# Norm of the ten rotated heads: squares split into a high and a low part, summed in the products' format

## The diff under test

The rotated heads now take the form that the other normed heads have: the square is split into a high part, by a copy on ScalarE, and a low part, by a subtraction on GpSimd, and the sum over the channels is two fp32r matmuls with ones instead of one float32 matmul. The pieces move by one step (the first chunk from step 4 to 5, the second from 5 to 6; the third stays at 6). ScalarE's wait for the head before moves from the logarithm to the copy. The subtractions are woven into GpSimd's list between its multiplies and its transfers.

```diff
-                put(KT * (t + 1) + 4 + c, "ones", t, c)
+                put(KT * (t + 1) + min(5 + c, 6), "ones", t, c)
...
+WIDE_END = max(slot for slot in SHARES if any(name == "wide" for name, _, _ in SHARES[slot]))
...
             @block.gpsimd
             def _(e):
+                def square_low(n):
+                    e.wait_ge(S.rope_square_high, n + 1)
+                    e.tensor_tensor(sq_lo[:, :], sq[:, :], sq_hi[:, :].bitcast(F32), ALU.subtract).then_inc(S.rope_square_low, 1)
+
+                lows = iter(range(len(ropes)))
                 for i in range(NT):
                     z = i % 2
+                    if ropes[0] + 1 == DECAY_AT + i:
+                        square_low(next(lows))
                     e.wait_ge(dc_landed[z], 80 * (i // 2) + 80)
                     e.wait_ge(S.ex_ready, i + 1)
                     e.tensor_tensor(exb[:, z], em[:, z], rf[:, z, :, 1, :], ALU.mult).then_inc(S.exb_ready, 1)
+                square_low(next(lows))
                 for z in range(2):
                     e.wait_ge(dc_stored[z], 64 * (NT // 2))
                 for d in range(2):
                     e.dma_start(mats[d][:, :, :], a_all[d, 0:WIDE]).then_inc(S.solve_landed, 16)
+                for t in ropes[2:]:
+                    if t + 1 <= WIDE_END:
+                        square_low(next(lows))
                 e.wait_ge(S.wide_done, 1)
                 for d in range(2):
                     e.dma_start(u_all[d, 0:WIDE], mats[d][:, :, :]).then_inc(S.u_stored, 16)
                     e.dma_start(rest[d], io["c_unit_rows"].rearrange("p (r c) -> p r c", c=CH)).then_inc(S.unit_landed, 16)
+                if WIDE_END + 2 in ropes or WIDE_END + 1 in ropes:
+                    square_low(next(lows))
                 e.wait_ge(S.u_stored, 32)
                 for d in range(2):
                     for q in range(SPLIT):
                         e.dma_start(mats[d][q * REST:(q + 1) * REST, :, :], a_all[d, WIDE:]).then_inc(S.rest_landed, 16)
+                for n in lows:
+                    square_low(n)
                 e.wait_ge(S.rest_done, 1)
...
                 def ones(t, c):
                     n0, n1 = CHUNKS[c]
+                    e.wait_ge(S.ones_ready, 1)
                     if kind_of(t) == "qk":
-                        e.wait_ge(S.ones_ready, 1)
                         e.wait_ge(S.square_low, qks.index(t) + 1)
-                        e.matmul(aux(u_of("ones", t, c))[:, 0:n1 - n0], ones_r[:, :], sq_hi[:, n0:n1], start=True, stop=False)
-                        return e.matmul(aux(u_of("ones", t, c))[:, 0:n1 - n0], ones_r[:, :], sq_lo[:, n0:n1], start=False, stop=True)
-                    acc_is_taken(e, t)
-                    return e.matmul(aux(u_of("ones", t, c))[:, 0:n1 - n0], ct["ones"], sq[:, n0:n1], start=True, stop=True)
+                    else:
+                        e.wait_ge(S.rope_square_low, ropes.index(t) + 1)
+                    e.matmul(aux(u_of("ones", t, c))[:, 0:n1 - n0], ones_r[:, :], sq_hi[:, n0:n1], start=True, stop=False)
+                    return e.matmul(aux(u_of("ones", t, c))[:, 0:n1 - n0], ones_r[:, :], sq_lo[:, n0:n1], start=False, stop=True)
...
                     e.activation(sq[:, :], acc_all(core, t % 2), ACT.Square).then_inc(acc_free[t % 2], 1)
+                    acc_is_taken(e, t)
+                    if n == 0:
+                        e.wait_ge(S.ready, len(qks))
+                    else:
+                        e.wait_ge(S.rope_scaled, n)
+                    e.activation(sq_hi[:, :], sq[:, :], ACT.Copy).then_inc(S.rope_square_high, 1)
...
-                            if c == 0 and kind_of(n) == "rope" and ropes.index(n) > 0:
-                                e.wait_ge(S.rope_scaled, ropes.index(n))
```

More of the change, by code:

```diff
@@ L426, in phase_proj @@
              "rows_exp", "rows_stored", "tables_landed", "off_landed", "diff_done", "em_ready", "ex_ready", "exb_ready",
-             "rope_rooted", "rope_steps", "rope_scaled", "rope_hi", "rope_lo",
+             "rope_square_high", "rope_square_low", "rope_rooted", "rope_steps", "rope_scaled", "rope_hi", "rope_lo",
              "first_landed", "first_zeroed", "solve_landed", "rest_landed", "unit_landed", "solve_steps", "wide_done", "rest_done", "u_stored")
```

## The computation

```python
def rms_norm(x, gain):
    y = xf * lax.rsqrt(jnp.mean(xf * xf, axis=-1, keepdims=True) + NORM_EPS)
    return (y * gain.astype(jnp.float32)).astype(x.dtype)
...
    u = rms_norm(h, norm_mix)
    proj = u @ w_in
...
    aq = apply_axial_rope(rms_norm(at_q.reshape(bsz, n, ATT_HEADS, HEAD_DIM), q_norm), ang)
    ak = apply_axial_rope(rms_norm(at_k.reshape(bsz, n, ATT_KV_HEADS, HEAD_DIM), k_norm), ang)
```

## Where the time went without the edit

| what | value |
|---|---|
| time, median of 3 (lowest, highest) | 2881.76 us (2877.56, 2882.58) |
| the profiled execution's own time; its span | 2878.17 us; 2876.4 us |
| busy in the span: PE, DVE, ACT, POOL | 96%, 55%, 33%, 11% |
| rotated heads' square (L746), 128x1280, each | 1,228 ns |
| high part of the other heads' squares (L823, ScalarE), 128x1280, each | 1,274 ns |
| low part of the other heads' squares (L889, VectorE), 128x1280, each | 1,493 ns |
| GpSimd multiply in the phase (L620), 128x1024, each | 2,408 ns |
| first solve: begins; ends; second solve ends | 459.4; 707.2; 874.3 us |

### Its profile

The page is one execution under the profiler, slowest core; times in us unless marked ns, Lnnn a source line. Parts: engine busy times, 40 slices in busy tenths (PEclk is TensorE's granted clock), DMA queues, the critical chain, the costliest instruction groups (busy, mean ns, idle before and its releaser), DMA issues.

```text
span 2876.4 us, 39024 instructions
## 1 busy us (share of the span) xinstructions
PE 2773.5 (96%) x16295; PEld 2369.1 (82%) x16295; DVE 1590.8 (55%) x2228; ACT 937.8 (33%) x1250; POOL 330.3 (11%) x428
## 2 busy tenths in 40 slices
PE   6999999999997998999999999999999999999998
PEld 5788888878786998888888888888888888888787
DVE  4667647998595665777745243343343344334732
ACT  5785443114342444444422022211111111111411
POOL 0000110000006884000052002000000000000300
PEclk9999999999998999999999999999999999999999
DMA  6137975224747776111086321111111111111111
GB/s 208 50 102 183 237 203 190 83 73 137 209 123 231 221 224 201 42 37 38 1 286 233 131 83 37 37 37 39 42 38 37 37 37 37 37 37 52 42 55 54
DMA packets 295694, 300.85 MB, mean 105 GB/s; under 512 B 53638, under 2 KB 248784, under 8 KB 294752
## 3 DMA queue, kind: packets, MB, share of 16 engines
q1 hardware_dynamic: 287728, 262.12, 30.3%
q0 software_dynamic: 7648, 35.72, 3.8%
q10 hardware_dynamic: 144, 0.52, 0.1%
HBM read 206.32 MB, written 85.44 MB: 101 GB/s over the span
## 4 chain that ended last, share of the span: by engine, by line
PE 43%; DVE 4%; ACT 2%; DMA 1%; issue 0%; POOL 0%; POOLq 0%; SPq 0%; ACTq 0%
PE psum L1786 42%; DVE tail_h L2066 1%; DVE tail_g L2112 1%; DVE tail_mid_lo L2115 1%; ACT tail_g L1962 1%; ACT tail_mid_hi L1966 1%; DVE x_lo L2050 1%; DMA tail_h<-z_silu 0%; PE psum L1854 0%; PE psum L1804 0%; DVE w_lo L185 0%; DMA dn_gated<-tail_h 0%; DMA x_lo<-dn_gated 0%; DMA w_stage<-in_w_ple_dram 0%; PE psum L1810 0%
## 5 line engine op out<-in xcount | busy, mean ns | idle before, releaser
L176 ACT ACTIVATE w_hi<-w_stage 128x1024 fp32r<-128x1024 f32 x149 | 157.5, 1057 | 902.5 <-PE psum L1786 875.9
L1786 PE MATMUL psum<-x_hi,w_hi 128*128 128x512 f32 (+1 forms) x1536 | 387.0, 360 | 9.3 <-issue 4.7
L1786 PE MATMUL psum<-x_lo,w_hi 128*128 128x512 f32 (+1 forms) x1536 | 384.4, 359 | 0.0
L1786 PE MATMUL psum<-x_hi,w_lo 128*128 128x512 f32 (+1 forms) x1536 | 383.7, 358 | 0.0
L722 PE MATMUL psum<-u_hi,w_hi 128*128 128x512 f32 (+1 forms) x1272 | 334.0, 371 | 14.1 <-DVE w_lo L185 8.7
L2066 DVE TENSOR_TENSOR tail_h<-tail_h,psum 128x1280 f32<-128x1280 f32 x136 | 202.0, 1487 | 248.5 <-PE psum L1786 248.5
L722 PE MATMUL psum<-u_lo,w_hi 128*128 128x512 f32 (+1 forms) x1272 | 319.0, 359 | 0.0
L722 PE MATMUL psum<-u_hi,w_lo 128*128 128x512 f32 (+1 forms) x1272 | 318.0, 358 | 0.0
L1786 PEld LDWEIGHTS psum<-x_hi,w_hi 128*128 128x128 f32 x1536 | 255.7, 188 | 54.8 <-issue 10.4
L1786 PEld LDWEIGHTS psum<-x_hi,w_lo 128*128 128x128 f32 x1536 | 255.9, 188 | 45.6
L1786 PEld LDWEIGHTS psum<-x_lo,w_hi 128*128 128x128 f32 x1536 | 255.8, 188 | 45.7
(11 more groups left out here) (232 smaller groups left out, 3708.9 us busy)
## 6 DMA issues: line engine op xcount, KB each, us to landing
w_stage<-in_w_in_dram SPq DMA_DIRECT2D x53, 512.0 KB, 5.0
w_stage<-in_w_up_dram SPq DMA_DIRECT2D x32, 512.0 KB, 4.0
w_stage<-in_w_down_dram SPq DMA_DIRECT2D x32, 512.0 KB, 3.8
dc_rows<-rows_gc_beta SPq DMA_DIRECT2D x40, 256.0 KB, 6.1
gates<-pj_out SPq DMA_DIRECT2D x16, 640.0 KB, 4.8
dn_o<-st_ob SPq DMA_DIRECT2D x80, 128.0 KB, 2.7
at_q_in<-at_qk SPq DMA_DIRECT2D x8, 1280.0 KB, 6.1
tail_g<-gates SPq DMA_DIRECT2D x16, 640.0 KB, 6.3
```

What stands on the lines that cost most here:

```text
L176: e.activation(self.hi[:, J % 2, :] if out is None else out, src, ACT.Copy).then_inc(self.high_done, 1)
L1786: ins = e.matmul(acc_chunk(core, t % 2, c), wt[:, k, cols], x(k)[:, n0:n1], start=(k == 0 and n == 0), stop=(k == n_k - 1 and n == 2))
```

## A guess before measuring

VectorE was taken to pace most of the projection phase from 480 us. Gaining 4.4 us in three early heads, less 1 for ScalarE's copy and 2 for the late reload, gave about 1.5 us faster: 2880 us, range 2873 to 2888.

## Timing with the edit

Run time stayed within half a per cent, up by 0.39%.

The changed kernel takes 2891.26 us (median of 7, 2888.22 to 2899.8) against 2881.03 us (median of 7); the ratio is 1.0039, 95% interval 1.0029 to 1.005. The forecast was 2880 us, range 2873 to 2888, no measurable change.

A forecast was written before the change was run, and what follows sets the result against it.

The forecast's parts named there:

- VectorE paces the phase from 480 to 706 us and from 760 us to the end of the solve: Projection phase, 390 to 880 us: VectorE sets the pace there, busy 39.45 us of a sample 40; TensorE, also full, runs beside it.
- VectorE's work there is unchanged: Other seven heads, after the solve starts at 459 us: VectorE's work stays the same, so TensorE's saving only gives it slack.
- GpSimd's 3 us: Subtraction added on GpSimd for each head: some 3 us, from its 2.41 us for 1,024 columns.
- Contention with VectorE as the strongest way to slower, 2889 us: Solve: GpSimd's contention with VectorE and the whole 5 us reload delay both land there, giving 2889 us; slower overall 0.22.
- The reload about 5 us late, costing some 2 us: Reload for the second solve, issued before at 725.24 us: goes out about 5 us later behind a subtraction; VectorE loses roughly 2 us.
- TensorE saves 1.45 us a head: Sums with ones on TensorE: 2.63 us a head replaced by two passes of 1.18 us, 14.5 us saved for ten heads.
- 4.4 - 1 - 2: Whole forecast: 4.4 us gained in early heads, 1 us returned by ScalarE's copy, 2 us lost to the late reload; about 1.5 us faster.
- Only the first three heads gain: Heads before the solve starts at 459 us: only there does TensorE pace the tiles, a gain of 4.4 us.
- the 1 us that the forecast put down for ScalarE's copy: Early heads: a 1.27 us copy ahead of the next weight's high part, which VectorE awaits, returns perhaps 1 us.

## Review

### Why the prediction was wrong

The main cause: GpSimd's subtraction of two SBUF tiles stops VectorE's operations whose two inputs also lie in SBUF. In the trace VectorE was busy 1613.5 us after the change against 1590.8 us before, with the same 2,228 instructions, and a pair of multiplies of the triangular solve that took 2.06 us took 4.78 us. With fills of about the same length in the subtraction's place, which write but read nothing and leave the low part out, the ratio to the kernel before fell from 1.0039 to 0.9986 (0.9976 to 0.9995), and VectorE was busy 1590.1 us. The Trainium skill, page "SBUF — State Buffer", section "SBUF: two separate sides", has VectorE and GpSimd share one pair of ports under an exclusive lock held for a whole instruction, taken by a VectorE instruction with two SBUF inputs only against a GpSimd instruction that reads SBUF; the pairs of 4.78 us beside the subtraction and of 2.06 us beside the fills agree.

The stop was there to be read in the trace of the kernel before, where GpSimd multiplies two SBUF tiles beside VectorE's weight split:

```profile
265.35 2.39 POOL L620 TENSOR_TENSOR dc_exb<-dc_em,dc_rows 128x1024 f32<-128x1024 f32 x1 [259.83 <-ACT dc_em L844]
266.73 2.09 DVE L185 TENSOR_TENSOR w_lo<-w_stage,w_hi 128x1024 fp32r<-128x1024 f32 x1
```

The split took 2.09 us instead of 1.22, and it did so five times between 266 and 335 us.

Point by point:

- *VectorE paces the phase from 480 to 706 us and from 760 us to the end of the solve.* Right, and it is what made the loss visible. VectorE is as full there as before, 98% and 96%, and the two parts of the solve are longer, 254.7 us for 247.8 and 121.0 us for 113.0 in the traces.
- *VectorE's work there is unchanged.* This is the step that failed. The instructions are unchanged; their durations are not. The sum charged GpSimd's 3 us to GpSimd alone. Six of the ten subtractions fell inside the solve, where VectorE has no slack, and each stopped it for 2.6 to 2.7 us, 16 us in the trace. With fills in their place the two parts of the solve took 248.0 and 112.9 us again. In the medians the whole change cost 10 us, and nearly 15 us when it was timed again.
- *Contention with VectorE as the strongest way to slower, 2889 us.* Named, with the right direction and near the measured time, but without a sum of its own, lumped with the late reload, and left out of the forecast. The price could have been bounded from the weight splits of 2.09 us above: every operand of the solve lies in SBUF, six or seven subtractions of some 3 us fall beside it, and if each stops VectorE for its length that is about 20 us.
- *The reload about 5 us late, costing some 2 us.* The delay was there: the reload went out 22.7 us after the first solve's last row instead of 18.0. The price was not seen. With fills in place of the subtractions the reload was as late, 23.3 us, and the kernel no slower than before the change; and with the seventh subtraction moved behind the reload, in a kernel whose TensorE did not wait for GpSimd, the ratio was 1.004 against 1.0044.
- *TensorE saves 1.45 us a head.* Mis-sized. The forecast took the lengths 1.02 and 0.59 us of the old float32 matmuls' rows, which overlap the next ones. By starts in the trace before, a 512-column sum delayed the following products by some 0.86 us (from 702.61 to 704.05 us for the sum and three products, which take 0.58 us alone) and a 256-column one by 0.42 us, 2.14 us a head; the new form takes 1.18 us, so 0.96 us are saved. The forecast's sum, 4.4 - 1 - 2, is also 1.4 and not 1.5.
- *Only the first three heads gain.* Right in kind. Counted from the square of the first head, the solve began 2.2 us sooner than before with fills of 1.79 us a head and 1.8 us sooner with fills of 2.93 us; three times 0.96 us would be 2.9, and the rest fits the 1 us that the forecast put down for ScalarE's copy, though no run shows it apart. With the subtraction it began 0.1 us later than before: the stops of 1.9 us in the three heads' weight splits used the gain up. About 1 us of it came back where TensorE did not wait for the subtraction. The other seven heads' 6.7 us of TensorE time give nothing visible: in the two kernels with fills the whole change is worth 0.06% and 0.14%.
- *TensorE's waits for the low part.* They were left out of the sum, 19.9 and 13.3 us in two traces, and rightly so, but for about 1 us in the early heads: without them, and with the subtractions kept, the kernel took 2893.04 us.

What stays open is why the medians at first lost 10 us where the solve was 15 us longer in the trace, and why the executions of the changed kernel spread as they do (2888 to 2901 us in eleven): the wait of VectorE for a weight between the two solves was 20.6 us in one trace and 27.0 us in the other, in a stretch full of transfers, and no run was made for it. Nor did any run give GpSimd an operation with a single SBUF input.

### What to carry to other kernels

Moving an elementwise operation with two SBUF inputs from VectorE to GpSimd can take nothing off VectorE while VectorE itself works on two SBUF inputs: the subtraction costs 1.49 us when VectorE does it, and it stopped VectorE for 2.7 us when GpSimd did. Before giving GpSimd such work, look at what VectorE executes at that moment. In the trace, compare the durations of VectorE's rows of the same shape: a stopped instruction shows as busy time, not as a wait.

### What the runs showed of the hardware

- The stop goes one way or the other by who comes first. The subtraction took 2.88 to 2.97 us where no VectorE operation held it up, and 4.02 us at 842.55 us, where a VectorE subtraction of 1,280 columns had begun 0.2 us earlier; VectorE's next operation then took 3.90 us instead of 1.22.
- VectorE's operations with one input in SBUF and the other in PSUM were not stopped. In the recurrence, in the trace before and after, GpSimd multiplies two SBUF tiles almost without a pause (some 0.61 us each), and the 150 of VectorE's 160 additions of 64x256 that ran beside it took 0.42 us, as the other ten did.
- GpSimd's fills cost 89 ns for 64 columns and 54 ns for 24 (1.79 us for twenty, 2.93 us for 54), and they did not lengthen VectorE's operations with two SBUF inputs.
- A float32 matmul with ones over 512 columns held up the next products by some 0.86 us; two fp32r passes over the same columns took 0.47 us.
